# First gating layer of an eight-core decoder trunk: order of evictions, norms, weight loads and token loads changed, v accumulated chunk by chunk

## Chip, cores and metric

The kernel runs on the 8 cores of one Trainium2 chip, each with its own data. The metric is the time in device microseconds of the slowest core, as the median of several executions.

Engines, as the profile names them: PE is TensorE's matmul, PEld its weight load, DVE VectorE, ACT ScalarE, POOL GpSimd, SP SyncE. SP and POOL issue the loads used here.

## Reference, cut to what matters

Four layers; layers 0 and 2 are pooling and gating, 1 and 3 convolution, and a feed-forward part follows each.

```python
def pool_gate_layer(x, hist, p0, g_norm, w_in, pool_w, pool_scale, ln_g, ln_b, w_s, b_s, w_out):
    h = rmsnorm(x, g_norm)
    z = h @ w_in                                   # columns [a | u | v]
    a = z[..., :D_POOL]
    uv = jax.nn.gelu(z[..., D_POOL:], approximate=False)
    u, v = uv[..., :D_GMLP], uv[..., D_GMLP:]
    v = layernorm(v, ln_g, ln_b)
    pool_out, new_hist = multiscale_pool(a, hist, p0, pool_w, pool_scale)
    gate_out = u * chunk_spatial_gate(v, w_s, b_s)
    out = jnp.concatenate([pool_out, gate_out], axis=-1) @ w_out
    return x + out, new_hist, v
```

D_MODEL is 1024; a, u and v have 512 columns each. A core has one prompt of 2048 tokens and 64 sample tokens.

## The kernel before, in words

A core keeps its tokens as X, with features on partitions: 8 chunks of 128 features by 2112 tokens, cut into tiles 0 to 3 of 512 tokens and tile 4 of 64. A is the normalised bf16 copy that matmuls read, and it holds the squares while a norm is worked out. `ring` holds weights in four pages.

Each engine has a program of its own, written out by hand; engines meet in semaphores only (`normed`, `vgelu`, `summed` and so on), and each runs its instructions in the order written. That order is what the change is about.

The norm of a tile has five steps. ACT squares X in two halves (`act_squares`, L935). DVE adds the 8 chunks of squares to one in three adds (`dve_add_chunks`, L1186). PE sums over partitions with one matmul by ones (`pe_norm`, L641). ACT takes logarithm and exponential (`act_log` L950, `act_exp` L955, together `act_root`). DVE scales the 8 chunks (`dve_apply`, L1197). The table `AB_NORMS` says in which step T of a gating layer which norm is worked out: in layer 0, step 0 does that of tile 1, step 1 that of tile 2, step 2 those of tiles 3 and 4.

A gating layer runs its steps T over the five tiles. Order of PE in a step (`pe_ab`): v in four groups of 8 matmuls (`mm8`, L653), each with 128 tokens as weights and a wait for all 8 normalised chunks ahead; the a part, four groups (with four small matmuls of the pooled mix of tile T-1, L748, in its middle); the norm sums of `AB_NORMS`; the output projection of tile T-1 (64 matmuls, `proj`); the u part, four groups; in step 0 the sum of the gate weights (L800); the gate matmuls (L730). Each group takes the next of 8 PSUM banks in turn (`pe_take`) and waits for what freed it.

Order of ACT (`act_ab`): squares of the coming norm, which in layer 0 wait for that tile's tokens; evictions of v with GELU (L1033); a copies (L1052, in steps after the first with the pooled mix L1003 in the middle); logarithm and exponential for v's layer norm and for the coming norm (L1056, L950, L1062, L955); u with GELU (L1020).

Order of DVE (`dve_ab`): adds of the coming norm; statistics of v (L1362, L1364); v less its mean times its root (L1370); the scaled chunks of the coming norm and the additions of the projection to X (L1211), one and one; the pooled parts (`dve_ab_pooled`, L1339, which wait for the last u matmul, since they overwrite what u reads); in step 0 the gate constants (L1393); the gate work (`dve_ab_gate`, L1318 and L1323). The masks of the gate weights of layer 0 (`dve_ws`, L1175 and L1177) come ahead of the layer.

POOL adds up the windows of the pooling (L556, ten adds in a step) and issues weights. Its order at the start: v weights, a weights, u and pool weights, gate weights (`pool_ws`), output weights (`load_out`), first feed-forward weights (`load_w1`). SP issues tile 0 in two halves, small tables, and then the other tiles: tile 1 when the v weights have landed, tile 2 when the u weights have, tiles 3 and 4 at once.

Of the kernel before, what the change touches and what calls it, by code (L numbers as in the profile page):

```python
# [32 lines left out]
PC_GLB = 136  # L33
# [60 lines left out]
def write_program(tables):  # L94
# [194 lines left out]

    def late_norm(l):  # L290

        return AB_NORMS[l][4][0]
# [79 lines left out]
    def sp_program():  # L372
# [153 lines left out]
    def pool_ab(l):  # L526
# [3 lines left out]
        for T in range(5):  # L530
# [4 lines left out]
            for g in range(4):  # L535
# [12 lines left out]
                for step in range(g + 1):  # L548
                    sh = 1 << step
                    lo = 2 * sh - 1  # L550
                    dst = fin if step == g else bufs[step % 2]
                    if step:
                        POOL.wait_ge(*summed.at((l, T, g, step - 1)))
                    elif g:
                        POOL.wait_ge(*summed.at((l, T, g - 1)))
                    POOL.e.tensor_tensor(out=sl(dst, lo, L), in0=sl(cur, lo, L), in1=sl(cur, lo - sh, L - sh), op=ALU.add  # L556
                                         ).then_inc(*summed.up((l, T, g, step) if step < g else (l, T, g)))
                    cur = dst
            if T < 3:
                POOL.wait_ge(*summed.at((l, T, 3)))  # L560
                POOL.e.tensor_copy(a_ext[:, :, 0:15], a_ext[:, :, 512:527]).then_inc(*halo.up((l, T + 1)))
# [190 lines left out]
    def pe_ab(l):  # L752
# [26 lines left out]
        for T in range(5):  # L779
            t = TILES[T]  # L780
            PE.wait_ge(*normed.at(("a", l, T, 7)))
            PE.wait_ge(*d_w[VA][0].at((l, "va")))
            m = min(t.n, 128)
            for k2 in range(t.n // 128 or 1):
                b = pe_take(("v", l, T, k2), vgelu, (l, T, k2))
                mm8(psum[:m, b, :], lambda k: at(T)[:, k, k2 * 128:k2 * 128 + m],
                    lambda k: w_v[:, k, :]).then_inc(*vacc.up((l, T, k2)))
            PE.wait_ge(*d_w[VA][1].at((l, "va")))
            four(aacc, "a", acopied, T, w_a, T > 0)
            if T < 4:  # L790
                for key in AB_NORMS[l][T]:
                    pe_norm(key)
                if T:
                    proj(T - 1)
            PE.wait_ge(*d_w[U][0].at((l, "u")))
            four(uacc, "u", ugelu, T, w_u)
            if T == 0:
                PE.wait_ge(*ready.at(("ws", l)))
                b = pe_take(("rs", l), ready, ("cst", l))
                PE.e.matmul(psum[:, b, :], lhsT=ones_b[:], rhs=wmT.rearrange("p h t -> p (h t)"), start=True, stop=True  # L800
                            ).then_inc(*rsum.up(l))
# [204 lines left out]
    def act_ab(l):  # L1006
# [15 lines left out]
        for T in range(5):  # L1022
            t, keys = TILES[T], AB_NORMS[l][T]
            m, ns = min(t.n, 128), t.n // 128 or 1
            if T < 4:
# [32 lines left out]
            if T < 4:  # L1058
# [4 lines left out]
            if T < 4:  # L1063
# [95 lines left out]
    def dve_program():  # L1159
# [7 lines left out]
        dve_ws(0)  # L1167
# [182 lines left out]
    def dve_ab(l):  # L1350
        i = l // 2
        for T in range(5):
            t, keys = TILES[T], AB_NORMS[l][T]
            m, ns = min(t.n, 128), t.n // 128 or 1
            if T < 4:
# [9 lines left out]
            DVE.wait_ge(*vstat.at((l, T, ns - 1)))  # L1365
            DVE.wait_ge(*vroot.at((l, T)))
# [15 lines left out]
            for o in range(8):  # L1382
                if T < 4:
# [5 lines left out]
            if T == 0:  # L1389
                DVE.wait_ge(*rsum.at(l))  # L1390
                DVE.wait_ge(*d_abp.at(l))
                for hd in range(4):
                    DVE.e.scalar_tensor_tensor(out=Cst[:, hd, :], in0=psum[:, banks.of["rs", l], 128 * hd:128 * hd + 128],  # L1393
                                               scalar=pc(PC_GLB + 4 * i + hd), in1=Cst[:, hd, :], op0=ALU.mult, op1=ALU.add
                                               ).then_inc(*ready.up(("cst", l, hd) if hd < 3 else ("cst", l)))
# [253 lines left out]
```

## Time and profile before

| | us |
|---|---|
| median of 3 runs | 2775.97 (2774.93 to 2776.18) |
| profiled execution | 2798.42 |
| its span (slowest core, core 4) | 2797.4 |
| core 0 of the same execution | 2774.4 |
| PE busy | 2671.8 (96%) |
| DVE busy | 1550.2 (55%) |
| ACT busy | 827.8 (30%) |
| POOL busy | 229.6 (8%) |

The page's table of engines gives busy time and share of the span. An engine other than PE may stand idle for long without cost. So the timeline is read for where PE stands idle, and for what it waits there. A line number often is that of a helper (L653 is every group of 8 matmuls), so a row is told by its place and its tensors. In the timeline, a row gives start and length, and in brackets the idle time ahead of it and what ended that.

### The profile page before, as it was taken

Reading aid. Unit: us, or ns where it says so; the run is one execution under the profiler, and the core shown is the slowest. Engines: PE = TensorE matmul, PEld = TensorE weight load, DVE = VectorE, ACT = ScalarE, POOL = GpSimd, SP = SyncE. Lnnn points to the kernel's source line nnn. Section 1 sums busy time; section 2 is a strip of 40 time slices with the busy share of each in tenths; the row PEclk is TensorE's granted clock in tenths of the full one; section 3 lists DMA queues with packets and bytes.
Section 4 is the critical chain, followed back from the end, with each engine's and each line's share of the span. In section 5 each row is a group of like instructions: output and inputs, shape, how many; then the busy total and the mean of one; then the engine's idle time right before and its main releaser. Section 6 shows DMA issues by size and latency. Waiting matters only on the chain.

```text
span 2797.4 us, 48686 instructions; the slowest of 8 cores (2769.4 to 2797.4 us)
## 1 busy us (share of the span) xinstructions
PE 2671.8 (96%) x19281; PEld 1263.0 (45%) x19281; DVE 1550.2 (55%) x2392; ACT 827.8 (30%) x1210; POOL 229.6 (8%) x217
## 2 busy tenths in 40 slices
PE   4999999999997999999999999999999899999997
PEld 1444444444553444444444444444455344444443
DVE  3666543447668764433567754433665786444346
ACT  3433112123237521121244321121321753111123
POOL 2211000001002100000022200000010120000000
PEclk8789999999999999999999999999999999999998
DMA  9207213040022604123040534123100280214003
GB/s 197 49 12 123 30 32 51 11 78 3 8 43 37 103 1 61 25 37 48 1 61 1 84 51 61 20 41 61 18 10 3 47 121 1 31 30 61 1 16 110
DMA packets 100990, 124.27 MB, mean 44 GB/s; under 512 B 25920, under 2 KB 65472, under 8 KB 100416
## 3 DMA queue, kind: packets, MB, share of 16 engines
q0 software_dynamic: 69008, 95.50, 23.0%
q1 hardware_dynamic: 31760, 25.66, 3.6%
q8 instruction: 158, 2.59, 0.4%
q14 instruction: 64, 0.52, 0.1%
HBM read 206.62 MB, written 14.15 MB: 79 GB/s over the span
## 4 chain that ended last, share of the span: by engine, by line
PE 88%; DVE 5%; issue 2%; ACT 2%; DMA 1%; DVEq 0%; ACTq 0%; SPq 0%; POOLq 0%
PE psum L653 73%; PE psum L825 8%; PE psum L896 4%; PE psum L860 3%; DVE A L1197 1%; DVE A L1186 1%; DMA X<-xT 1%; DMA ring<-ab_w_in 0%; ACT work L970 0%; DVE X L1197 0%; ACT A L1122 0%; PE psum L641 0%; ACT work L1111 0%; DVE A L1456 0%; ACT A L1118 0%
## 5 line engine op out<-in xcount | busy, mean ns | idle before, releaser
L653 PE MATMUL psum<-A,ring 128*128 128x512 bf16 (+1 forms) x6656 | 1196.0, 341 | 8.8 <-DVE A L1323 6.1
L653 PE MATMUL psum<-work,ring 128*128 128x512 bf16 (+1 forms) x5120 | 927.3, 342 | 0.0
L653 PEld LDWEIGHTS psum<-A,ring 128*128 128x128 bf16 x6656 | 552.9, 99 | 631.3 <-issue 84.6
L970 ACT ACTIVATE work<-psum 128x512 f32<-128x512 f32 x528 | 315.1, 597 | 1386.6 <-PE psum L653 1374.6
L1211 DVE TENSOR_TENSOR X<-psum,X 128x512 f32<-128x512 f32 x660 | 451.3, 689 | 406.7 <-PE psum L653 388.8
L1241 DVE TENSOR_TENSOR work<-psum,work 128x512 bf16<-128x512 f32 x528 | 362.5, 691 | 550.1 <-ACT work L970 549.8
L653 PEld LDWEIGHTS psum<-work,ring 128*128 128x128 bf16 x5120 | 431.8, 98 | 482.8
L825 PE MATMUL psum<-A,ring 128*32 128x512 bf16 x4096 | 223.2, 381 | 3.1 <-DVE A L1197 3.1
L1197 DVE SCALAR_TENSOR_TENSOR A<-X,pcols_sb,n_rt 128x512 bf16<-128x512 f32 x252 | 189.7, 775 | 15.3 <-ACT n_rt L955 15.3
L825 PEld LDWEIGHTS psum<-A,ring 128*32 128x32 bf16 x4096 | 119.8, 97 | 105.9 <-issue 5.5
L935 ACT ACTIVATE A<-X 128x2048 bf16<-128x2048 f32 (+1 forms) x77 | 132.9, 1753 | 69.7 <-DVE X L1211 38.0
L444 POOL DMA_DIRECT2D ring<-ffn_w x48 | 42.7, 893 | 1048.6 <-PE psum L653 984.3
L860 PE MATMUL psum<-ring,work 128*32 128x507 bf16 (+8 forms) x2176 | 126.2, 386 | 0.0
L896 PE MATMUL psum<-work 128*128 128x512 bf16 x512 | 112.5, 379 | 0.2
L1186 DVE TENSOR_TENSOR A<-A 128x2048 bf16<-128x2048 bf16 (+1 forms) x129 | 88.5, 687 | 36.4 <-ACT A L935 27.1
L1079 ACT ACTIVATE work<-psum 128x512 f32<-128x512 f32 x64 | 38.0, 598 | 181.5 <-PE psum L825 181.5
L653 PE MATMUL psum<-ring,A 128*128 128x512 bf16 (+1 forms) x272 | 71.1, 426 | 19.1 <-DVE A L1197 13.1
L1432 DVE TENSOR_TENSOR ring<-psum,work 128x512 bf16<-128x512 f32 x64 | 44.2, 691 | 77.6 <-PE psum L825 73.9
L860 PEld LDWEIGHTS psum<-ring,work 128*32 128x32 bf16 x2176 | 57.1, 98 | 66.1 <-issue 16.8
L896 PEld LDWEIGHTS psum<-work 128*128 128x128 bf16 x512 | 49.8, 98 | 61.5 <-issue 2.0
L556 POOL TENSOR_TENSOR work<-work 128x526 f32<-128x526 f32 (+7 forms) x70 | 72.5, 1036 | 18.7 <-ACT work L1052 10.6
L1370 DVE TENSOR_SCALAR work<-work 128x512 bf16<-128x512 f32 (+1 forms) x34 | 36.2, 1120 | 44.7 <-ACT work L1062 44.7
(126 smaller groups left out, 1050.6 us busy)
## 6 DMA issues: line engine op xcount, KB each, us to landing
ring<-ffn_w POOLq DMA_DIRECT2D x32, 1024.0 KB, 16.7
ring<-ffn_w POOLq DMA_DIRECT2D x16, 2048.0 KB, 16.6
ring<-c_w_pw POOLq DMA_DIRECT2D x4, 2048.0 KB, 17.3
yT<-X SPq DMA_DIRECT2D x8, 1024.0 KB, 4.2
ring<-ab_w_in POOLq DMA_DIRECT2D x6, 1024.0 KB, 14.3
X<-xT SPq DMA_DIRECT2D x3, 2048.0 KB, 24.3
ring<-ab_w_out POOLq DMA_DIRECT2D x2, 2048.0 KB, 33.4
work<-c_w_pw POOLq DMA_DIRECT2D x2, 2048.0 KB, 17.7
```

Source lines behind the costliest of these rows:

```text
L556: POOL.e.tensor_tensor(out=sl(dst, lo, L), in0=sl(cur, lo, L), in1=sl(cur, lo - sh, L - sh), op=ALU.add).then_inc(*summed.up((l, T, g, ste ...
L653: ins = PE.e.matmul(out, lhsT=lhs(k), rhs=rhs(k), start=(k == 0), stop=(k == 7), skip_group_check=True)
L825: ins = PE.e.matmul(parts(psum[32 * q:32 * q + 32, b, :]), lhsT=w[:, k, 32 * blk:32 * blk + 32], rhs=phase(q, k), start=(k == 0), stop=(k ...
L860: ins = PE.e.matmul(psum[32 * j:32 * j + 32, b, d:512], lhsT=dg[:, 9 * j + d, :], rhs=gluP[:, 4 * c + j, 0:512 - d], start=(d == 0), stop= ...
L896: ins = PE.e.matmul(psum[:, b, :], lhsT=pw2[:, k, o * 128:(o + 1) * 128], rhs=sil[r % 2][:, k, :], start=(k == 0), stop=(k == 7), skip_gro ...
L935: ACT.e.activation(out=norm_sq(key, lo, hi), in_=xphase(key[2], lo, hi) if phased(key) else X[:, lo:hi, t.x0:t.x0 + t.n], func=AF.Square). ...
L970: ACT.e.activation(out=rbs[n % 2], in_=psum[:, banks.of["h", l, q, ti, j], :], func=AF.Relu).then_inc(*relued.up((l, q, ti, j)))
L1186: DVE.e.tensor_tensor(out=norm_sq(key, 0, w), in0=norm_sq(key, 0, w), in1=norm_sq(key, w, 2 * w), op=ALU.add).then_inc(*added.up(key + (w, ...
L1197: DVE.e.scalar_tensor_tensor(out=out, in0=x, scalar=pc(norm_gain(key) + c), in1=r, op0=ALU.mult, op1=ALU.mult).then_inc(*normed.up(key + ( ...
L1211: DVE.e.tensor_tensor(out=x, in0=ps, in1=x, op=ALU.add).then_inc(*xnew.up(key))
L1241: DVE.e.tensor_tensor(out=hb[:, j, :] if ti < 4 else hb[:, :, :NS], in0=psum[:, banks.of["h", l, q, ti, j], :] if ti < 4 else smp(psum[:, ...
L1432: DVE.e.tensor_tensor(out=gluP[:, blk, :], in0=ps, in1=sg, op=ALU.mult).then_inc(*glu.up((l, blk)))
```

## The change

In layer 0, steps 0 and 1 (`first_tiles`):

- PE accumulates v chunk by chunk in four banks at once, each chunk after its own scaled chunk, with one wait less ahead (`v_by_chunks`). The norm sum comes behind the u part (and behind the sum of the gate weights in step 0), no longer ahead of it.
- ACT evicts v first; the squares of the coming norm stand behind v's exponential and ahead of u, its logarithm and exponential behind u.
- DVE does the adds of the coming norm and its 8 scaled chunks behind the pooled parts and ahead of the gate work; in step 0 the gate constants lie between the two.
- The masks of the gate weights stand behind v's statistics.

In layer 2 the sum of the gate weights and the gate constants come first in the layer on PE and DVE.

Loads: gate weights go ahead of the a weights. `load_out` is issued behind POOL's adds of step 0, `load_w1` behind those of step 1. SP issues tile 1 when the a weights have landed, and each later tile when the one ahead of it has.

```diff
+    def first_tiles(l, T):
+        return l == 0 and T < 2
@@ sp_program
             if t == 1:
-                SP.wait_ge(*d_w[VA][0].at((0, "va")))
-            if t == 2:
-                SP.wait_ge(*d_w[U][0].at((0, "u")))
+                SP.wait_ge(*d_w[VA][1].at((0, "va")))
+            else:
+                SP.wait_ge(*d_x[t].at("x"))
@@ pool_program
         load_va(0, 0)
+        pool_ws(0)
         load_va(0, 1)
         load_u(0)
-        pool_ws(0)
-        load_out(0)
-        load_w1(0, 0)
@@ pool_ab, behind the adds of a step
+            if l == 0 and T == 0:
+                load_out(0)
+            if l == 0 and T == 1:
+                load_w1(0, 0)
@@ pe_ab
+        def v_by_chunks(T):
+            PE.wait_ge(*d_w[VA][0].at((l, "va")))
+            b4 = [pe_take(("v", l, T, k2), vgelu, (l, T, k2)) for k2 in range(4)]
+            for k in range(8):
+                PE.wait_ge(*normed.at(("a", l, T, k)))
+                for k2 in range(4):
+                    ins = PE.e.matmul(psum[:, b4[k2], :], lhsT=at(T)[:, k, k2 * 128:k2 * 128 + 128], rhs=w_v[:, k, :],
+                                      start=(k == 0), stop=(k == 7), skip_group_check=True)
+                    if k == 7:
+                        ins.then_inc(*vacc.up((l, T, k2)))
...
         for T in range(5):
+            if T == 0 and l:
+                gate_sums()
+            if first_tiles(l, T):
+                v_by_chunks(T)
+            else:
+                v_by_groups(T)
             PE.wait_ge(*d_w[VA][1].at((l, "va")))
             four(aacc, "a", acopied, T, w_a, T > 0)
             if T < 4:
-                for key in AB_NORMS[l][T]:
-                    pe_norm(key)
+                if not first_tiles(l, T):
+                    for key in AB_NORMS[l][T]:
+                        pe_norm(key)
                 if T:
                     proj(T - 1)
             PE.wait_ge(*d_w[U][0].at((l, "u")))
             four(uacc, "u", ugelu, T, w_u)
-            if T == 0:
-                PE.wait_ge(*ready.at(("ws", l)))
...
+            if T == 0 and l == 0:
+                gate_sums()
+            if first_tiles(l, T):
+                for key in AB_NORMS[l][T]:
+                    pe_norm(key)
@@ act_ab
-            if T < 4:
+            if first_tiles(l, T):
+                act_squares(keys[0], 0)
+                act_squares(keys[0], 1)
+                gelu_u(T)
+                act_root(keys[0])
+            elif T < 4:
@@ dve_ab
+            if T == 0 and l:
+                gate_constants()
...
             DVE.wait_ge(*vstat.at((l, T, ns - 1)))
+            if l == 0 and T == 0:
+                dve_ws(0)
+                DVE.wait_ge(*ready.at(("ws", 0)))
...
             dve_ab_pooled(l, T)
-            if T == 0:
-                DVE.wait_ge(*rsum.at(l))
-                DVE.wait_ge(*d_abp.at(l))
...
+            if first_tiles(l, T):
+                dve_add_chunks(keys[0])
+                if T == 0:
+                    gate_constants()
+                for o in range(8):
+                    dve_apply(keys[0], o)
             if T < 4:
                 dve_ab_gate(l, T)
```

## Rows read from the trace of the kernel before

**Rows 1.** Cores: span and mean granted TensorE clock of each.

```profile
core 0: 2774.4 us, clock 0.987
...
core 4: 2797.4 us, clock 0.979
```

**Rows 2.** Waits of PE, core 0, 0 to 110 us: total, times, longest.

```profile
PE psum L653 <- DVE A L1197: 13.7, 2, 7.3
```

**Rows 3.** Timeline, core 0, 0 to 60: start, us, engine, line, out<-in, count, idle before.

```profile
13.35 0.95 POOL L444 DMA_DIRECT2D ring<-ab_w_out  x1
...
16.36 0.58 PE L641 MATMUL psum<-A,ones_b 128*128 128x512 bf16 x1 [16.36 <-DVE A L1186]
...
18.56 5.39 DVE L1197 SCALAR_TENSOR_TENSOR A<-X,pcols_sb,n_rt 128x512 bf16<-128x512 f32 x8 [2.34 <-ACT n_rt L955]
...
22.02 40.25 SPq L384 DMA_DIRECT2D X<-xT  x4
...
24.20 8.54 PE L653 MATMUL psum<-ring,A 128*128 128x512 bf16 x32 [7.25 <-DVE A L1197]
...
32.57 7.07 PE L653 MATMUL psum<-A,ring 128*128 128x512 bf16 x31
...
42.26 3.71 ACT L935 ACTIVATE A<-X 128x2048 bf16<-128x2048 f32 x2 [23.81 <-DMA X<-xT]
...
46.76 2.54 DVE L1186 TENSOR_TENSOR A<-A 128x2048 bf16<-128x2048 bf16 x3
...
49.21 3.86 ACT L1052 ACTIVATE work<-psum 128x512 f32<-128x512 f32 x4
...
49.82 9.39 PE L653 MATMUL psum<-A,ring 128*128 128x512 bf16 x32
...
50.47 1.06 POOL L556 TENSOR_TENSOR ring<-work 128x526 f32<-128x526 f32 x1 [33.71 <-ACT work L1052]
...
53.09 1.28 ACT L1056 ACT_TABLE_LOAD   x1
...
55.46 4.78 DVE L1370 TENSOR_SCALAR work<-work 128x512 bf16<-128x512 f32 x4 [2.58 <-ACT work L1062]
```

**Rows 4.** Timeline, core 0, 60 to 110.

```profile
62.97 0.50 POOL L561 COPY work<-work 128x60 f32<-128x60 f32 x1
...
67.27 0.68 DVE L1339 SCALAR_TENSOR_TENSOR A<-ring,work 128x512 bf16<-128x512 f32 x1
...
67.98 8.64 PE L653 MATMUL psum<-ring,A 128*128 128x512 bf16 x31 [6.43 <-DVE A L1197]
...
72.21 1.13 DVE L1393 SCALAR_TENSOR_TENSOR work<-psum,pcols_sb,work 128x128 f32<-128x128 f32 x4
...
73.44 0.75 DVE L1318 SCALAR_TENSOR_TENSOR work<-psum,pcols_sb,work 128x512 f32<-128x512 f32 x1
...
85.52 20.88 PE L653 MATMUL psum<-A,ring 128*128 128x512 bf16 x94
...
106.24 1.06 PE L730 MATMUL psum<-work 128*128 128x128 bf16 x16
...
106.65 1.90 DVE L1339 SCALAR_TENSOR_TENSOR A<-ring,work 128x512 bf16<-128x512 f32 x3 [2.13 <-PE psum L653]
```

**Rows 5.** Timeline, core 0, 105 to 150.

```profile
107.13 7.07 PE L653 MATMUL psum<-ring,A 128*128 128x512 bf16 x31
```

**Rows 6.** Stretches, core 0: length, busy of engines, PE clock, DMA, GB/s.

```profile
68.00:72.00 4.00, 4.00 (x11) 1.48 (x11) 3.31 (x10) 2.67 (x3) 0.00 (x0) 0.55 1.07 220
```

**Rows 7.** DMA, core 0: queue q0 in 16 to 22; one issue, us to landing.

```profile
q0 software_dynamic: 1024, 1.03, 117.9%
...
ring<-ab_w_out POOLq DMA_DIRECT2D x1, 2048.0 KB, 51.1
```

**Rows 8.** Timeline, core 0, 1416 to 1475 (layer 2, tile 1).

```profile
1431.14 3.57 PE L653 MATMUL psum<-ring,A 128*128 128x512 bf16 x8 [5.97 <-DVE work L1393]
...
1434.50 4.81 PE L653 MATMUL psum<-A,ring 128*128 128x512 bf16 x16
```

More of the change, by code:

```diff
@@ L777, in proj, with gate_sums, v_by_groups @@
                 pe_norm(key)
-        for T in range(5):
-            t = TILES[T]
+        def gate_sums():
+            PE.wait_ge(*ready.at(("ws", l)))
+            b = pe_take(("rs", l), ready, ("cst", l))
+            PE.e.matmul(psum[:, b, :], lhsT=ones_b[:], rhs=wmT.rearrange("p h t -> p (h t)"), start=True, stop=True
+                        ).then_inc(*rsum.up(l))
+        def v_by_chunks(T):
[8 more added lines that the diff above has]
+                        ins.then_inc(*vacc.up((l, T, k2)))
+        def v_by_groups(T):
             PE.wait_ge(*normed.at(("a", l, T, 7)))
             PE.wait_ge(*d_w[VA][0].at((l, "va")))
-            m = min(t.n, 128)
-            for k2 in range(t.n // 128 or 1):
+            m = min(TILES[T].n, 128)
+            for k2 in range(TILES[T].n // 128 or 1):
                 b = pe_take(("v", l, T, k2), vgelu, (l, T, k2))
@@ L787, in pe_ab @@
                     lambda k: w_v[:, k, :]).then_inc(*vacc.up((l, T, k2)))
+        for T in range(5):
+            if T == 0 and l:
[4 more added lines that the diff above has]
+                v_by_groups(T)
             PE.wait_ge(*d_w[VA][1].at((l, "va")))
@@ L1024, in act_ab @@
             m, ns = min(t.n, 128), t.n // 128 or 1
-            if T < 4:
+            if T < 4 and not first_tiles(l, T):
                 for key in keys:
@@ L1057, in act_ab @@
                              ).then_inc(*vlog.up((l, T)))
-            if T < 4:
+            if T < 4 and not first_tiles(l, T):
                 for key in keys:
@@ L1166, in dve_program @@
             dve_apply(("a", 0, 0), c)
-        dve_ws(0)
         for l in range(DEPTH):
@@ L1351, in dve_ab, with gate_constants @@
         i = l // 2
+        def gate_constants():
+            DVE.wait_ge(*rsum.at(l))
+            DVE.wait_ge(*d_abp.at(l))
+            for hd in range(4):
+                DVE.e.scalar_tensor_tensor(out=Cst[:, hd, :], in0=psum[:, banks.of["rs", l], 128 * hd:128 * hd + 128],
+                                           scalar=pc(PC_GLB + 4 * i + hd), in1=Cst[:, hd, :], op0=ALU.mult, op1=ALU.add
+                                           ).then_inc(*ready.up(("cst", l, hd) if hd < 3 else ("cst", l)))
         for T in range(5):
@@ L1354, in dve_ab @@
             m, ns = min(t.n, 128), t.n // 128 or 1
-            if T < 4:
+            if T == 0 and l:
+                gate_constants()
+            if T < 4 and not first_tiles(l, T):
                 for key in keys:
@@ L1382, in dve_ab @@
             for o in range(8):
-                if T < 4:
+                if T < 4 and not first_tiles(l, T):
                     for key in keys:
```

8 lines of the change are left out of this document (removed).

## The prediction, made before the changed kernel ran

> **What bounds the kernel now.** I read the spans of the cores first [rows 1]. The slowest core of the profiled execution, core 4, spans 2797.4 us at a granted clock of 0.979, and the execution took 2798.42 us, so 1.0 us lies around the span. That is 22.5 us above the median of 2775.97. Core 0 (2774.4 us, clock 0.987) is the slowest of the undisturbed ones; with 1.0 around it, it gives 2775.4, which is 0.6 under the median. All working below is on core 0 and is carried over to the median as a difference. The page's table of engines says that TensorE (PE) is busy 96% of the span, so only PE's idle stretches can be won or lost. PE's waits up to 110 us [rows 2] show the first kind of stall that the change touches, 13.7 us in two waits for normalised tokens. I then followed the timeline of the first two tiles [rows 3, 4].
>
> Before: v of tile 0 starts at 24.20, the a part at 32.57, and PE is out of work from about 39.6 (32.57 plus 7.07), the second kind. The next instruction in its order is the norm sum of tile 1, whose tokens land only at 42.26; the u part runs from 49.82; v of tile 1 starts at 67.98. From there to the gate of tile 1 at 106.24 and to v of tile 2 at 107.13 PE hardly waits, since the norm of tile 2 lies beside the output projection of tile 0. A third stall lies in layer 2: PE waits 5.97 us for the gate constants [rows 8].
>
> **The change, part by part (core 0).**
>
> *Opening of tile 0.* The old order waits for all 8 chunks of VectorE's (DVE's) normalisation (18.56 plus 5.39). By chunks, v needs chunk 0 and the v weights. Those land at 22.0, for SyncE (SP) issues tokens of tile 1 on their landing, at 22.02 [rows 3]. So v starts at 22.0, 2.2 earlier; the number of matmuls is the same. It takes 8.4 (24.20 to 32.57), the a part 7.1: 30.4 and 37.5. The a and u weights must be there. Weights alone move 1.03 MB in 6 us [rows 7]: 1.16 MB behind v's (a part and the gate weights, which the change puts ahead of it) take 6.8, with landing about 29 to 30; u's 1 MB 6 more, about 36 to 37. My estimate is that neither is waited for, by a margin under 1 us. u runs 37.5 to 44.7: at full clock, because the idle stretch ahead of it is gone (before it took 9.39 after one [rows 3]). The sum of gate weights behind u costs nothing new, it has only been moved behind it.
>
> *DVE and ScalarE (ACT) on tile 0.* ACT now evicts v at once: a table load 1.28 after v's end, four evictions of 0.5, then four a copies, which took 3.86 without a wait; here they follow PE, so the last ends at 38.9. From a table load to the normalised v took 55.46 - 53.09 = 2.4, of which a norm's logarithm (0.5), now gone: DVE's four subtractions start at 40.8 and take 4.78 (45.6). The masks of the gate weights (1.1) lie in DVE's idle time ahead of that, as the weights land early. The pooled parts start when DVE is free (u ended at 44.7), and take 72.21 - 67.27 = 4.9: 50.5. Squares of tile 1 take 3.71 on ACT [rows 3] and are ready by then if the tokens land before 46.8. They are now issued at the a weights' landing, 8 us later than before (30 for 22), but have only u's weights beside them where they had more; before they took 20.2, here I take 13: 43. The later token tiles and load_out move behind POOL's sums of tile 0.
>
> *Norm of tile 1, now bare.* Adds 2.54 (53.0), sum 0.15 on. From that sum to the first scaled chunk it took 18.56 - 16.36 = 2.2; now a table load of 1.28 comes in, as ACT has just evicted u: 56.7. One chunk and the hand-over to PE are 0.9 (5.39 / 8 and 24.20 less 23.95): v of tile 1 starts at 57.6, against 67.98, **10.4 us earlier**. The gate constants (1.13 [rows 4]) lie between the adds and the first scaled chunk, under ACT's part. The gate matmuls of tile 0 wait behind the norm sum on PE, but in idle time. DVE's gate work (4 by 1.7) comes behind the 8 scaled chunks, ends about 69 and is wanted by the projection at 75.
>
> *Tile 1 on PE.* From v to the gate it took 106.24 - 67.98 = 38.3 [rows 4], with 0.7 of waiting at a norm sum that is no longer there: 37.6, to 95.2. Chunked v hands its four results over together and needs a table load before the evictions; DVE and the banks behind it still meet the next matmuls (two bank releases are due within about 1 us), I add 0.1: 95.3.
>
> *Norm of tile 2, now bare as well.* This is the price. Its squares are early, but DVE's adds now stand behind the pooled parts of tile 1, which wait for the last u matmul. The chain is: 0.4 to DVE's start (106.65 less 106.24), pooled parts 2.4, adds 2.54, hand-over 0.15, sum to scaled chunk with table load 3.5, all 8 chunks 5.39 (v of tile 2 is not chunked, it waits for chunk 7), hand-over 0.25: 14.6. v of tile 2 starts at 109.9, against 107.13: **2.8 us later**. And it starts after an idle stretch. v of tile 1 did so and took 8.64, with a granted clock of 0.55 in 68 to 72 [rows 4, 6], mostly the 1.2 GHz level; v of tile 2 took 7.07 [rows 5]. That adds 1.6. PE leaves v of tile 2 **4.4 us later** than before, and since it has next to no idle time behind that, the loss stays. Bounds: 0 and 3 for the clock in the whole opening, and 0 to 1.2 off for the subtractions if the POOL sums beside them end sooner.
>
> *Layer 2.* The sum of the gate weights and the constants move to its start. Before, v's fourth group of tile 1 took the bank that those constants free, and PE stood 5.97 us until 1431.14 [rows 8]. This stall goes: 24 matmuls were done at 1425.2, the rest end at 1426.9. Next late is the bank of the a part's first group, freed by the first gate instruction of DVE; it ran 0.75 [rows 4] from the constants' end, to about 1431.85, and now comes 1.13 earlier and frees the bank at 1430.7. So an idle stretch of 3.9 remains. If the clock falls as after 5.97, sixteen a matmuls take about 6.4 (24 took 8.0 from 1431.14; at the 1.2 GHz level 0.43 each, then 0.22), to 1437.1; before they ended at about 1439.2: gain 2.0. If it doesn't fall, the fourth gate bank is the limit and the gain is 3.4. I take 2.0, as 5.97 is the nearest row. At the layer's start the moved DVE work (1.13) and one matmul lie ahead of statistics that are wanted only after the a copies.
>
> Sum: 4.4 - 2.0 = +2.4. From the profiled 2775.4 that is 2777.8; from the median, **2778.4**, a slow-down under 0.1%. Bounds of these terms: about 2774 to 2781.
>
> **Rivals.**
>
> *Output weights late (slower).* load_out was issued at 13.35 [rows 3] and landed 51.1 later, 64.4 [rows 7]. It now stands behind POOL's ten sums of tile 0, which took 50.47 to 62.97 [rows 3, 4] and will run about 34 to 46.5. The projection wants the weights at 57.6 + 17.5 = 75. Alone, 2 MB need 12 us by the rate above; beside tokens the same transfer got its data from about 44 to 64.4, 20 us, which makes 68. From 27 us on PE waits for it one for one, and token tiles 2 to 4 now fall in just this stretch. At 5 us late: 2783.4. Chance 0.13.
>
> *Tokens of tile 1 or u's weights late.* If the tokens take 20.2 again from 30 on, they land at 50.2, squares end at 53.9 in place of 50.5: 3.4 more, 2781.8. It decides from a landing at 46.8. For it: the issue is 8 us later. Against it: less is queued beside them. Chance 0.14.
>
> *The opening's gain is kept (faster).* If the norm of tile 2 stayed covered, 10.4 + 2.0 would be won: 2763.6. The order of DVE's instructions speaks against it: nothing of that norm's adds can start before the last u matmul. It holds only if I misread that order or a wait. Chance 0.07.
>
> *A table switch costs twice what its row shows.* Two switches are now bare. In the trace the load at 53.09 starts 0.02 behind the last copy (49.21 + 3.86) and lasts 1.28, with nothing before it. If something in it only hides there and each cost 1.28 more, the time is 2.6 more, 2781.0. Chance 0.03. The Trainium skill ("ScalarE: Activation LUTs", section "What ACT_TABLE_LOAD costs") gives a drain of about 1.38 us beside the 1.28 us of each switch; this trace shows the load alone.
>
> **How the numbers follow.** Forecast as worked out 0.60; the rivals 0.13, 0.14, 0.07, 0.03; 0.03 for smaller gains below 2770. A measurement of this kernel tells about 0.2% (5.6 us) from no change, so faster is below 2770.4 and slower above 2781.5. Faster: the third rival and most of the rest, 0.09. Slower: most of the first, half of the second, and the forecast's upper tail, 0.26. Same: 0.65. The range takes in the bounds, the second rival and half of the first at its upper end: 2771 to 2785.
>
> **What would show it.** Right: v of tile 0 at 22.0 and of tile 1 near 57.6; DVE idle until the last u matmul of tile 1, then pooled parts, adds, table load, eight chunks in a row, and v of tile 2 near 110 with a low clock; no wait for L1393's counterpart in layer 2, but one of about 4 for the first gate instruction. Wrong: PE waiting for ab_w_out ahead of the projection; ACT's squares of tile 1 waiting beyond 47; v of tile 2 within 1 us of the last u matmul.

## The result, and the profile after

The changed kernel takes 2782.6 us (median of 6 executions, 2781.48 to 2785.25), the kernel before in the same series 2775.2 (8 executions). That is **7.3 us slower**; the ratio is 1.0027, with a 95% interval of 1.0016 to 1.0039. In some executions a part of the cores runs at a lower granted clock; times here are medians over the executions in which the eight cores end within 15 us of each other, and where two cores of a profiled execution end over 20 us behind the rest, these two are left out of its figures.

The page of the profiled execution (2782.78 us), its head and table of engines, and under it the view of the cores:

```profile
span 2781.7 us, 48707 instructions; the slowest of 8 cores (2777.8 to 2781.7 us)
...
PE 2655.5 (95%) x19281; PEld 1261.3 (45%) x19281; DVE 1551.2 (56%) x2392; ACT 832.6 (30%) x1214; POOL 229.8 (8%) x217
```

```profile
core 0: 2779.0 us, clock 0.985
...
core 4: 2781.7 us, clock 0.984
```

PE's work is the same in count; what grew is time in which it stands. ACT has four instructions more, the table loads. Against [rows 1] core 0 is 4.6 us longer, and it is no longer the core that sets the end. Timeline of core 0, the rows that answer to [rows 3 to 5]:

```profile
21.11 9.23 PE L798 MATMUL psum<-ring,A 128*128 128x512 bf16 x32 [2.75 <-DMA ring<-ab_w_in]
...
30.18 7.07 PE L659 MATMUL psum<-A,ring 128*128 128x512 bf16 x31
...
38.51 7.07 PE L659 MATMUL psum<-A,ring 128*128 128x512 bf16 x32 [1.26 <-DMA ring<-ab_w_in]
...
40.45 5.03 DVE L1420 TENSOR_SCALAR work<-work 128x512 bf16<-128x512 f32 x4 [2.18 <-ACT work L1094]
...
45.83 1.33 DVE L1375 SCALAR_TENSOR_TENSOR A<-ring,work 128x512 bf16<-128x512 f32 x1 [0.34 <-PE psum L659]
...
51.62 2.55 DVE L1222 TENSOR_TENSOR A<-A 128x2048 bf16<-128x2048 bf16 x3
...
54.32 0.59 PE L647 MATMUL psum<-A,ones_b 128*128 128x512 bf16 x1 [8.53 <-DVE A L1222]
...
57.85 5.39 DVE L1233 SCALAR_TENSOR_TENSOR A<-X,pcols_sb,n_rt 128x512 bf16<-128x512 f32 x8 [2.64 <-ACT n_rt L987]
59.13 8.81 PE L798 MATMUL psum<-ring,A 128*128 128x512 bf16 x31 [2.51 <-DVE A L1233]
...
96.68 1.90 DVE L1375 SCALAR_TENSOR_TENSOR A<-ring,work 128x512 bf16<-128x512 f32 x3 [6.36 <-PE psum L659]
...
101.78 0.59 PE L647 MATMUL psum<-A,ones_b 128*128 128x512 bf16 x1 [5.36 <-DVE A L1222]
...
105.32 5.39 DVE L1233 SCALAR_TENSOR_TENSOR A<-X,pcols_sb,n_rt 128x512 bf16<-128x512 f32 x8 [3.69 <-ACT n_rt L987]
...
110.96 8.69 PE L659 MATMUL psum<-ring,A 128*128 128x512 bf16 x31 [6.89 <-DVE A L1233]
```

The reader is to see three things. v of tile 1 (59.13) starts 8.85 earlier than in [rows 4]. Ahead of v of tile 2 (110.96) the norm stands bare: two idle stretches, 5.36 and 6.89, where [rows 5] had none, and 8.69 for the same matmuls that took 7.07. And the a and u weights now hold PE up (1.26 here).

The change wins and loses in four places. Each is measured between marks in PE's timeline, on core 4 after, which is the slowest, and on core 0 before, the core that the prediction works on. First PE's timeline of core 4 after, then of core 0 before:

```profile
32.12 7.07 PE L659 MATMUL psum<-A,ring 128*128 128x512 bf16 x32 [1.54 <-DMA ring<-ab_w_in]
40.35 7.07 PE L659 MATMUL psum<-A,ring 128*128 128x512 bf16 x32 [1.16 <-DMA ring<-ab_w_in]
...
683.53 0.52 PE L655 MATMUL psum<-A,ones_b 128*128 128x512 bf16 x1
...
798.22 2.12 PE L892 MATMUL psum<-ring,work 128*32 128x512 bf16 x36
...
2037.85 0.38 PE L655 MATMUL psum<-A,ones_b 128*128 128x512 bf16 x1
2038.07 3.06 PE L659 MATMUL psum<-A,ring 128*128 128x64 bf16 x64
2042.04 1.47 PE L857 MATMUL psum<-A,ring 128*32 128x512 bf16 x12 [0.91 <-DVE A L1233]
```

```profile
675.64 0.52 PE L649 MATMUL psum<-A,ones_b 128*128 128x512 bf16 x1 [2.62 <-DVE A L1282]
...
790.33 1.91 PE L860 MATMUL psum<-ring,work 128*32 128x512 bf16 x32
...
2032.16 0.38 PE L649 MATMUL psum<-A,ones_b 128*128 128x512 bf16 x1 [2.45 <-DVE A L1282]
2032.37 2.03 PE L653 MATMUL psum<-A,ring 128*128 128x64 bf16 x64
2036.35 1.91 PE L825 MATMUL psum<-A,ring 128*32 128x512 bf16 x32 [1.95 <-DVE A L1197]
```

| stretch | before, core 0 | after, core 4 | difference |
|---|---|---|---|
| start to the norm of layer 1 (layer 0 and its feed-forward part) | 675.6 | 683.5 | +7.9 |
| layer 1's norm to its first convolution (L860, L892) | 114.7 | 114.7 | 0 |
| from there over the rest of layer 1 and over layer 2 to the norm of layer 3 | 1241.8 | 1239.6 | -2.2 |
| layer 3's norm to its last convolution | 196.9 | 198.5 | +1.6 |
| rest of the span | 545.3 | 545.3 | 0 |
| span | 2774.4 | 2781.7 | +7.3 |

(Each figure is rounded, so a column can miss its span by 0.1.) The third row holds the move in layer 2. Its timeline on core 0, against [rows 8]:

```profile
1425.45 6.85 PE L659 MATMUL psum<-ring,A 128*128 128x512 bf16 x31
...
1436.24 6.47 PE L659 MATMUL psum<-A,ring 128*128 128x512 bf16 x16 [3.94 <-DVE work L1354]
...
1442.55 1.03 PE L754 MATMUL psum<-A,ring 128*128 128x512 bf16 x3
```

The wait of 5.97 for the gate constants is gone, one of 3.94 for the first gate instruction stands in its place.

The fourth row is a granted clock. The norm of layer 3 is followed by 64 small matmuls and then by the first projection (L825, L857). The view of stretches, 10 us from the norm of layer 3 on, core 0 before and core 4 after; the columns are those of [rows 6]:

```profile
2032.20:2042.20 10.00, 8.05 (x177) 5.26 (x180) 8.13 (x14) 3.20 (x4) 0.06 (x1) 1.00 0.21 33
```

```profile
2037.90:2047.90 10.00, 9.09 (x146) 5.72 (x148) 8.13 (x14) 3.20 (x4) 0.05 (x1) 0.66 0.22 31
```

The instructions are the same, and so is the idle time ahead: 2.45 before, and after 2.24 in front of the first of the two norm sums, which starts 0.21 ahead of the row shown. But the clock is 0.66 for 1.00, and the 64 small matmuls take 3.06 for 2.03. That part costs nothing: the wait for the first scaled chunk behind them shrinks from 1.95 to 0.91, and the projection starts 4.19 behind the norm in both. The 1.6 comes from the projection itself, which still begins at the lower clock (shown under "All undone"). All eight cores show the lower clock, while before none did.

### The profile page after: what moved, and what is told of

Read it like the earlier page. It is cut to its first block, busy times and chain, and to the rows that moved or that the text cites. A ratio compares the mean times of both kernels' runs of the same rounds, so it can differ in the third digit from the quotient of the medians.

```text
span 2781.7 us, 48707 instructions; the slowest of 8 cores (2777.8 to 2781.7 us)
## 1 busy us (share of the span) xinstructions
PE 2655.5 (95%) x19281; PEld 1261.3 (45%) x19281; DVE 1551.2 (56%) x2392; ACT 832.6 (30%) x1214; POOL 229.8 (8%) x217
## 3 DMA queue, kind: packets, MB, share of 16 engines
q8 instruction: 158, 2.59, 0.4%
## 4 chain that ended last, share of the span: by engine, by line
PE 87%; DVE 6%; issue 3%; ACT 2%; DMA 1%; DVEq 0%; POOL 0%; ACTq 0%; POOLq 0%
PE psum L659 72%; PE psum L857 8%; PE psum L928 4%; PE psum L892 2%; DVE A L1222 1%; DVE A L1233 1%; DMA ring<-ab_w_in 1%; ACT A L1159 1%; ACT work L1002 0%; DVE X L1233 0%; PE psum L647 0%; DVE A L1375 0%; ACT work L1148 0%; PE psum L798 0%; DVE A L1503 0%
## 5 line engine op out<-in xcount | busy, mean ns | idle before, releaser
L659 PE MATMUL psum<-A,ring 128*128 128x512 bf16 (+1 forms) x6656 | 1180.9, 338 | 14.9 <-DVE work L1354 6.4
L857 PE MATMUL psum<-A,ring 128*32 128x512 bf16 x4096 | 223.1, 381 | 1.3 <-DVE A L1233 1.3
L857 PEld LDWEIGHTS psum<-A,ring 128*32 128x32 bf16 x4096 | 119.8, 97 | 103.9 <-issue 3.5
L892 PE MATMUL psum<-ring,work 128*32 128x507 bf16 (+8 forms) x2176 | 126.8, 387 | 0.0
L892 PEld LDWEIGHTS psum<-ring,work 128*32 128x32 bf16 x2176 | 57.2, 98 | 66.9 <-issue 18.1
L558 POOL TENSOR_TENSOR work<-work 128x526 f32<-128x526 f32 (+7 forms) x70 | 72.6, 1037 | 18.2 <-ACT work L1084 9.9
L647 PE MATMUL psum<-A,ones_b 128*128 128x512 bf16 (+1 forms) x43 | 15.3, 359 | 47.8 <-DVE A L1222 47.8
```

The source lines that it names most:

```text
L659: ins = PE.e.matmul(out, lhsT=lhs(k), rhs=rhs(k), start=(k == 0), stop=(k == 7), skip_group_check=True)
L857: ins = PE.e.matmul(parts(psum[32 * q:32 * q + 32, b, :]), lhsT=w[:, k, 32 * blk:32 * blk + 32], rhs=phase(q, k), start=(k == 0), stop=(k ...
L892: ins = PE.e.matmul(psum[32 * j:32 * j + 32, b, d:512], lhsT=dg[:, 9 * j + d, :], rhs=gluP[:, 4 * c + j, 0:512 - d], start=(d == 0), stop= ...
```

## The experiments

Twelve kernels, in three series; each has its own executions of the kernel before beside it. The second column gives the median, then the number of executions and their lowest and highest. The executions of before beside them number 19, 15 and 22 and lie between 2774.4 and 2777.2. In the table, v1 and v2 are the starts of v of tiles 1 and 2, "layer 0 end" is the start of layer 1's norm (L655 above). These come from PE's timelines of the profiled executions; "median core" is the median over the cores.

| kernel | us (executions) | before beside it | difference | v1, median core | v2, median core | layer 0 end, median and slowest |
|---|---|---|---|---|---|---|
| before | | | 0 | 66.5 | 105.3 | 673.3, 675.6 |
| changed | 2782.6 (6: 2781.5 to 2785.3) | 2775.2 | +7.3 | 59.5 | 111.3 | 681.3, 683.5 |
| e0_all_undone | 2776.1 (5: 2774.2 to 2776.8) | 2775.7 | +0.4 | 66.9 | 106.1 | 674.3, 677.6 |
| e1_step0_only | 2771.3 (8: 2770.7 to 2773.7) | 2775.5 | -4.3 | 64.6 | 102.6 | 670.5, 672.4 |
| e10_step1_only | 2796.0 (1) | 2775.5 | +20.5 | 72.7 | 125 | 695.4, 695.8 |
| e2_no_layer2 | 2786.7 (6: 2784.8 to 2788.1) | 2775.5 | +11.2 | 59.7 | 112.1 | 682.2, 684.9 |
| e3_layer2_only | 2774.5 (8: 2773.7 to 2775.4) | 2775.5 | -1.0 | 66.6 | 105.8 | 673.8, 676.0 |
| e4_old_loads | 2786.8 (8: 2785.4 to 2788.1) | 2775.9 | +10.9 | 63.6 | 115.1 | 685.1, 687.4 |
| e6_v2_chunks | 2781.2 (7: 2779.5 to 2783.6) | 2775.9 | +5.3 | 59.1 | 106.4 | 677.8, 682.8 |
| e8_v1_chunks | 2767.2 (10: 2765.3 to 2769.5) | 2775.9 | -8.7 | 59.8 | 97.9 | 666.0, 667.6 |
| e7_adds_early | 2765.2 (6: 2763.0 to 2765.5) | 2775.9 | -10.8 | 57.8 | 96.8 | 664.4, 668.1 |
| e5_filled | 2779.2 (4: 2778.0 to 2784.6) | 2775.7 | +3.5 | 59.8 | 111.5 | 679.1, 680.6 |
| e11_gate_w_late | 2785.5 (8: 2783.9 to 2786.4) | 2775.7 | +9.8 | 62.0 | 114.1 | 684.2, 687.0 |
| e12_e7_gate_w_late | 2763.9 (10: 2763.2 to 2765.9) | 2775.7 | -11.8 | 59.1 | 97.8 | 665.3, 666.0 |

The time of e10_step1_only rests on one execution; in its profiled execution, another one, six cores end at 2790.3 to 2794.5, which agrees with it.

**Tile 1's half without tile 2's.**

```diff
-        return l == 0 and T < 2
+        return l == 0 and T < 1
```

> The changed kernel with step 1 of layer 0 as before: the norm of tile 2 lies beside the projection of tile 0 again, v of tile 1 by groups; all else (loads, step 0, layer 2) as in the changed kernel. Theory (the norm of tile 2 stands bare behind u): v of tile 2 follows the gate of tile 1 by 0.9 us instead of about 14.7 us behind the last u matmul, and runs at full clock, 7.1 instead of 8.7. Layer 0 ends about 14 us earlier than in the changed kernel: 2782.7 - 14 = 2768.7, ratio to before 0.9975. Rival (the loss comes from the loads: tokens of tile 1 and u's weights late): the step 1 order is free, time stays near 2781, ratio 1.002.

Timeline of PE, core 0:

```profile
65.36 9.62 PE L659 MATMUL psum<-ring,A 128*128 128x512 bf16 x31 [7.26 <-DVE A L1233]
...
103.52 1.06 PE L736 MATMUL psum<-work 128*128 128x128 bf16 x16
104.42 7.07 PE L659 MATMUL psum<-ring,A 128*128 128x512 bf16 x31
```

v of tile 2 stands right behind the gate again, at full clock, as in [rows 4, 5]. The gain against the changed kernel is 11.6 us and not the 14 expected, since this edit also put v of tile 1 back to groups: it waits for the eighth chunk (7.26) instead of the first.

**The same with v of tile 1 by chunks**, which makes norm and v of tile 2 the only difference from the changed kernel.

```diff
-            if first_tiles(l, T):
+            if l == 0 and T < 2:
                 v_by_chunks(T)
```

> The kernel with the norm of tile 1 behind u of tile 0 but that of tile 2 where it was before (the run of that half alone took about 2770.7 with v of both tiles by groups), and now v of tile 1 by chunks, as in the changed kernel. Theory: v of tile 1 starts at 59 to 60.5 instead of 65.4 (behind the first chunk, not the eighth), and with the matmuls waiting chunk by chunk 3.5 to 5 us come back: 2766 to 2767.5. Rival (chunk by chunk the matmuls run colder and end with the eighth chunk anyway): under 1.5 us, 2769 to 2771.

2767.2, as the theory had it. v of tile 1 starts 4.8 earlier than in the run above, at 59.8 on the median core, and the time is 4.4 less. So **the bare norm of tile 2 alone costs the changed kernel 16.0 us** (+7.3 less -8.7): the layer ends 15.3 later on the median core, of which the start of v of tile 2 (111.3 for 97.9) is 13.4 and most of the rest the clock in that v (8.5 to 10.0 on the eight cores for 7.07).

**Tile 2's half without tile 1's**, with the old loads and without the move in layer 2.

```diff
-        return l == 0 and T < 2
+        return l == 0 and T == 1
```

> The kernel before with only step 1 of layer 0 changed (norm of tile 2 behind u on PE, ACT and DVE, v of tile 1 by chunks); loads, step 0 and layer 2 as before. Theory: the bare chain costs 14.6 - 0.7 = 13.9 us and the clock 1.6, v by chunks gives back about 4 us, as v of tile 1 starts behind the first scaled chunk and not the eighth: +11.5, 2787.5, ratio 1.004. Rival (loads): within 3 us of before, ratio below 1.001.

Timeline of PE and of DVE, core 0:

```profile
72.79 9.40 PE L796 MATMUL psum<-ring,A 128*128 128x512 bf16 x31 [12.24 <-DVE work L1390]
...
116.04 0.59 PE L645 MATMUL psum<-A,ones_b 128*128 128x512 bf16 x1 [5.36 <-DVE A L1219]
...
125.22 8.98 PE L657 MATMUL psum<-ring,A 128*128 128x512 bf16 x31 [6.89 <-DVE A L1230]
```

```profile
58.99 7.18 DVE L1230 SCALAR_TENSOR_TENSOR A<-X,pcols_sb,n_rt 128x512 bf16<-128x512 f32 x8
...
71.03 1.13 DVE L1390 SCALAR_TENSOR_TENSOR work<-psum,pcols_sb,work 128x128 f32<-128x128 f32 x4
```

The bare norm is the same to the hundredth (5.36 and 6.89). But 20.5 came instead of 11.5, from a cost that neither theory had. v by chunks takes four banks at once, and one of them is freed only by the gate constants (L1390), which in this order stand behind the scaled chunks and the pooled parts: all of v waits 12.24, although its scaled chunks are written from 59 to 66.2. In the changed kernel the constants lie ahead of the scaled chunks, and this wait doesn't arise.

**The move in layer 2, undone and alone.** The diffs put `gate_sums` and `gate_constants` of layer 2 back behind u and the pooled parts, and leave only that move.

```diff
-            if T == 0 and l:
-                gate_sums()
...
-            if T == 0 and l:
-                gate_constants()
```

> The changed kernel with layer 2 as before (sum of gate weights and gate constants at the end of step 0). Theory: the wait of 6.0 us in v of tile 1 in layer 2 is back in place of one of 3.9, 2.0 to 2.9 us more in layer 2. Open is what layer 3 does: its first projection ran 1.7 us longer in the changed kernel, at a lower granted clock. If the layer-2 move causes that, it goes, and the time is +0.3 to +1.2 (2783.5); if it hangs on the time at which layer 3 is met, anything between: +0.3 to +2.9.

> The kernel before with only the layer 2 part of the change. Theory: 2.0 to 2.9 us less in layer 2, and the rest as before: 2773, ratio 0.9991. If the layer-2 move also lowers the clock at layer 3's start: 1.7 of it is lost again, 2774.8, ratio 0.9998.

Timelines of PE, core 0, without the move and with it alone:

```profile
1437.95 3.57 PE L659 MATMUL psum<-ring,A 128*128 128x512 bf16 x8 [5.98 <-DVE work L1391]
```

```profile
1430.59 6.11 PE L657 MATMUL psum<-A,ring 128*128 128x512 bf16 x16 [3.94 <-DVE work L1353]
```

The wait of 5.98 is back without the move; with it alone 3.94 stands there. On the median core the stretch over layer 2 takes 1241.2 before and 1238.7 with the move alone, 1242.1 in the changed kernel without the move and 1239.5 with it: 2.5 and 2.6 less. The time of the kernel with the move alone falls by 1.0 only, as the clock at the norm of layer 3 takes 1.7 back (198.7 there, on a kernel in which layer 0 is as before); this 1.0 is hardly clear of the noise (2773.7 to 2775.4, beside 2774.4 to 2776.9). Without the move the time is 3.9 above the changed kernel, more than the 0.3 to 2.9 expected: the stretch has 2.6 of it, and in the profiled execution layer 0 ends 0.9 to 1.4 later, for which the edit gives no reason.

**The old order of loads.**

```diff
-                SP.wait_ge(*d_w[VA][1].at((0, "va")))
+                SP.wait_ge(*d_w[VA][0].at((0, "va")))
...
         load_u(0)
+        pool_ws(0)
+        load_out(0)
+        load_w1(0, 0)
```

> The changed kernel with the order of its loads undone alone: output and first up weights are issued from GpSimd ahead of the gate weights again, the u weights behind the first a weights, and the tokens behind the x of their tile. Theory (the new order of the loads pays in layer 0): in the changed kernel the u weights are waited for until 38.5 us and the gate weights let VectorE start the pooled parts at 45.8; in the old order both land later by what the weights put ahead of them take, u weights by 2 to 4 us, and all behind them moves with it: v of tile 1 at 61 to 65 instead of 59.1 and 2785 to 2788. Rival (the queues are full in either order): v of tile 1 within 1 us of 59.1, and 2781.7 to 2783.7.

What ran is the order of the kernel before, as in the diff: the gate weights behind the u weights and ahead of the output weights, the tokens of tile 1 behind the v weights and those of tile 2 behind the u weights.

```profile
40.48 9.69 PE L657 MATMUL psum<-A,ring 128*128 128x512 bf16 x32 [3.73 <-DMA ring<-ab_w_in]
...
62.70 8.83 PE L796 MATMUL psum<-ring,A 128*128 128x512 bf16 x32 [2.13 <-DVE A L1231]
```

In PE's timeline of core 0 u waits 3.73 for its weights (3.3 to 5.3 over the cores, 1.0 to 1.9 with the new loads), and takes 9.69 where it took 7.07. v of tile 1 starts 4.1 later on the median core: 3.6 us slower than the changed kernel, within the expectation. The new order of loads pays.

**v of tile 2 by chunks too.**

```diff
-            if first_tiles(l, T):
+            if l == 0 and T < 3:
                 v_by_chunks(T)
```

> The changed kernel with v of tile 2 by chunks too, as tiles 0 and 1 have it: four banks at once, each of their matmuls as its chunk of the scaled tile is written. Theory (what tile 2 lost is the bare chain of its norm, of which 6.9 us lie between the sum of squares and the eighth chunk): v of tile 2 starts behind the first chunk, at about 106.5 instead of 111.0 on core 0, the eighth chunk ends where it did, and what is left behind it is a quarter of the last groups: 3 to 4.5 us back, 2778 to 2779.5. Rival (the same four banks are not free, or the matmuls wait for each chunk as long): under 1.5 us back, 2781 to 2783.

Timeline of PE, core 6, the slowest of this run:

```profile
22.59 9.52 PE L798 MATMUL psum<-ring,A 128*128 128x512 bf16 x32 [4.12 <-DMA ring<-ab_w_in]
34.70 15.50 PE L659 MATMUL psum<-A,ring 128*128 128x512 bf16 x64 [2.59 <-DMA ring<-ab_w_in]
...
64.24 9.18 PE L798 MATMUL psum<-ring,A 128*128 128x512 bf16 x32 [2.13 <-DVE A L1233]
```

On the median core v of tile 2 starts 4.9 earlier and layer 0 ends 3.5 earlier, as the theory wants. The time is only 2.0 better where 3 to 4.5 were expected, with ranges that overlap (2779.5 to 2783.6 and 2781.5 to 2785.3). In the profiled execution core 6 waited 4.12 and 2.59 for weights and kept 0.7 of the gain. From here on each run is to be read by two numbers, the median core and the slowest.

**Filler matmuls in the bare stretch**, 22 ahead of the norm sum of tile 2 and 28 ahead of v of tile 2; their results are never used.

```diff
+            filled = l == 0 and T == 2
+            if filled:
+                b = pe_take(("v", l, T, 0), vgelu, (l, T, 0))
+                fill(b, 28)
```

> The changed kernel with matmuls whose results are never used in TensorE's bare stretch around the norm of tile 2: 22 ahead of its sum, 28 ahead of v of tile 2, into banks that are taken at that place anyway, each 512 columns as the real ones. Theory (8.69 us for v of tile 2 instead of 7.07 is the clock that fell while TensorE waited): the bare stretches 5.36 and 6.89 us are mostly full, v of tile 2 starts where it did (110 to 112, relative to the sum of squares 8.8 to 9.2 later) and takes 7.0 to 7.3, so 1.4 to 1.7 us come back: about 2781. Rival (the 8.69 are the matmuls waiting for their chunks or their banks): still 8.5 to 8.8, 2782 to 2783.

```profile
103.43 6.21 PE L809 MATMUL psum<-ring,ones_b 128*128 128x512 bf16 x28
111.16 7.07 PE L663 MATMUL psum<-ring,A 128*128 128x512 bf16 x32 [1.53 <-DVE A L1246]
```

The changed kernel, core 0, in the first 4 us of v of tile 2, with the columns of [rows 6]:

```profile
111.00:115.00 4.00, 4.00 (x12) 1.46 (x13) 3.27 (x6) 0.39 (x1) 0.00 (x0) 0.59 0.02 4
```

v of tile 2 starts where it did and takes 7.07 on all eight cores. So the 1.6 us were the clock, which is 0.59 behind the bare stretch. The median of four executions is 3.8 us better than the changed kernel; as they reach from 2778.0 to 2784.6, that says little of how much came back. In the profiled execution layer 0 ends 2.2 earlier on the median core, and layer 3 took 197 instead of 198.6 on five of the eight cores.

**Additions of the squares of tile 1 between the pooled parts of tile 0**, on top of e8_v1_chunks.

```diff
+                dve_ab_pooled(l, T, (0,))
+                dve_add_chunks(keys[0])
+                dve_ab_pooled(l, T, (1, 2, 3))
+                gate_constants()
```

> The run with v of tile 1 by chunks and the norm of tile 2 in its old place, and in VectorE's list the three additions of the squares of tile 1 put ahead of three of the four pooled parts of tile 0, and the gate constants behind them. Theory (the norm of tile 1 is bare and waits for VectorE, which has 5.8 us of pooled parts ahead of its additions): the additions start 3 to 4 us earlier, at about 47.5, unless the squares (that end about 47) hold them; v of tile 1 starts 2 to 3.5 us earlier than in that run, less what z of tile 0's pooled parts then cost behind it: 1.5 to 3 us back, 2763.5 to 2765.5. Rival (the gate matmuls of tile 0, which want all four pooled parts, then hold TensorE ahead of v of tile 1): the same time as that run within 1 us.

```profile
48.15 2.55 DVE L1222 TENSOR_TENSOR A<-A 128x2048 bf16<-128x2048 bf16 x3
...
56.24 8.76 PE L798 MATMUL psum<-ring,A 128*128 128x512 bf16 x32 [3.10 <-DVE A L1233]
```

The additions start at 48.15 for 51.62. The median core has v of tile 1 at 57.8, 2.0 earlier, and 2.0 us come back (2765.2). That these are the same 2.0 is not shown: on the slowest core of the profiled execution layer 0 ends 0.5 later than in the run it is compared with (668.1 for 667.6), since that core waited 4.13 for its a weights, and layer 3 took 1.7 less on it.

**Gate weights loaded behind the u weights**, in the changed kernel and in the quickest one.

```diff
-        pool_ws(0)
         load_va(0, 1)
         load_u(0)
+        pool_ws(0)
```

> The changed kernel with one load moved: the two transfers of the gate weights (160 KB) behind the second a weights and the u weights instead of ahead of them. Theory (a and u of tile 0 wait 0.2 to 2.6 us for weights because the queue of GpSimd has these 160 KB ahead of them): both waits shrink by about 0.6 to 1.2 us on each core, VectorE meets the masks' data in time or up to 2 us late behind its statistics of v of tile 0 (it asks for them at 35.7 and has until 37.7, when z needs to start): 2781 to 2782. Rival (the transfers share the engines with the tokens of tile 1 and land when they land): the waits stay within 0.3 us, 2782.2 to 2783.2; if the masks are late by more than 2 us, v of tile 1 is 1 to 3 us later and 2784 to 2786.

> The quickest run so far (norm of tile 1 behind u of tile 0, its additions between the pooled parts, norm of tile 2 in its old place, v of tiles 0 and 1 by chunks; 2765.1) with the gate weights loaded behind the u weights. As in the run of that move alone: 2763.5 to 2764.5 if the weights' waits go, 2765 if they don't, 2766 to 2768 if the masks come late.

Timelines of the changed kernel with this edit, core 0, PE and DVE:

```profile
28.99 13.98 PE L659 MATMUL psum<-A,ring 128*128 128x512 bf16 x64
```

```profile
43.20 1.11 DVE L1211 TENSOR_TENSOR work<-work 128x512 bf16<-128x512 bf16 x1 [8.95 <-DMA work<-wsTs]
...
52.97 2.55 DVE L1222 TENSOR_TENSOR A<-A 128x2048 bf16<-128x2048 bf16 x3
```

The waits for a and u weights are gone on every core, but the masks get their data at 43.20, 8.95 us after VectorE asks for it, and hold all behind them: 2.5 us slower. In the quickest kernel the same lateness makes the median core 0.9 later at the end of layer 0, and the time does not get worse. The cores' ends of layer 0 lie within 1.6 us (664.4 to 666.0) where they had 6.5 (661.6 to 668.1): DVE waits on every core for one transfer that lands at 43.4 to 45.1. The spans of the other executions bear this out in part: they lie 3.8 us apart from core to core, median of ten, where e7_adds_early has 5.9, median of six. Whether time is won by it is not shown: beside their own executions of before the two kernels differ by 1.0, and their ranges (2763.2 to 2765.9, 2763.0 to 2765.5) cover each other. Together they are the fastest, 10.8 and 11.8 us below before.

**All undone.** `first_tiles` is switched off, and so are the moves in layer 2 and in the loads.

> The changed kernel's source with every part switched off, so that the program is that of before: a second look at it. Theory on the stretch from the norm of layer 3 to its last convolution (196.9 us at clock 1.00 on all cores of before, 198.6 at 0.79 on all of after, and both kinds within one run of others): it is not a matter of the change, so here too it comes out as either of the two kinds, core by core, 2775 to 2777. Rival (an order or length of work in the changed kernel brings the cold start of that stretch): 196.9 on all cores again.

2776.1, and layer 3 takes 196.9 at a clock of 1.00 on all eight cores again. The rival holds, so far as two profiles can say. What costs the 1.6 shows in the stretch from 5 to 10 us behind the norm of layer 3, in which PE works on the projection. The changed kernel, core 0 (norm at 2035.1), and e12_e7_gate_w_late, core 0 (norm at 2017.9), where layer 3 takes 197.0:

```profile
2040.10:2045.10 5.00, 5.00 (x73) 2.40 (x69) 4.79 (x9) 0.07 (x1) 0.00 (x0) 0.73 0.00 0
```

```profile
2022.90:2027.90 5.00, 5.00 (x100) 2.77 (x92) 4.79 (x9) 0.13 (x1) 0.00 (x0) 1.00 0.01 3
```

In both the clock falls at the norm (0.59 and 0.66 in the 5 us ahead of these rows). In e12_e7_gate_w_late it is back when the projection starts, and the small matmuls' delay lies under their wait, so that nothing is lost; in the changed kernel it is not back, and 73 matmuls run where 100 do. The kinds found, with the clock of the 10 us from the norm on:

- 196.8 to 197.0 at 1.00: before, this run and e10_step1_only, every core.
- 198.5 to 198.8 at 0.66: the changed kernel and e11, every core; e3, e4 and e6, seven of eight.
- 198.5 to 198.6 at 0.83, with the small matmuls at their 2.03, so that the fall comes behind them: e2, every core; one core each of e3 and e6.
- 196.8 to 197.0 at 0.83, with the small matmuls longer: e12, every core; one core of e4.
- The second and the fourth kind among the cores of e1, e5, e7 and e8.

That it is the clock is shown; what in a program decides the kind is open. The move in layer 2 is not needed for the fall, as e2 has one without it, though a later one, and it is enough for it, as e3 has one with the move alone. The idle time just ahead is the same in all.

## Why the prediction was right or wrong

The forecast was 2778.4 in a range of 2771 to 2785, most likely no measurable change. The measured 2782.6 lies inside the range, but +7.3 instead of +2.4, and so just over the bound of 0.2% on the slower side, which had a chance of 0.26. The range reached up to 2785 for weights and tokens that come late; of that 1.3 us came, and the rest of the way was made by terms that the sum did not have, so that the number lies inside is in part luck. The sum went 2.4, then +1.0 on core 0 in layer 0, +2.5 because another core is the slowest, -0.2 from there to layer 3, +1.6 in layer 3: 7.3.

*Opening.* v of tile 0 was forecast at 22.0 and came at 21.11, but took 9.23 for 8.4; the a part was forecast at 30.4 and came at 30.18. **"My estimate is that neither is waited for, by a margin under 1 us" failed**: on core 0 u waited 1.26, on others a up to 2.08 and u up to 1.87.

*DVE on tile 0.* Subtractions were forecast at 40.8 and came at 40.45. The pooled parts took 5.8 instead of 4.9; the first of them ran 1.33 (0.68 in [rows 4]), in part beside POOL's sums. With u's wait this put v of tile 1 at 59.13 for 57.6: 8.85 earlier than before, not 10.4.

*Bare norm of tile 2.* From DVE's start behind the last u matmul to v of tile 2 the forecast's terms give 14.2; measured 14.3 (96.68 to 110.96). Clock 1.6 forecast, 8.69 less 7.07 measured, and shown by the filler run. Core 0 thus lost 5.4 in layer 0 (681.0 less 675.6) and not 4.4, all of the difference being upstream of this chain.

*Carrying core 0 over to the median.* **"All working below is on core 0" was the step that missed most.** Of the six cores whose figures are used, core 0 was the latest before, with v of tile 1 at 67.98; core 2 had it at 64.45. In the changed kernel v of tile 1 comes at 58.4 to 60.3 on all. So core 0 won 8.85 there and core 2 only 4.7, while each paid the same bare norm behind: layer 0 ends 8.0 later on the median core, 5.4 on core 0, and core 4 is the slowest. That core 0 was so late was chance: over the 56 executions of before beside the experiments every core is the slowest in 4 to 9 of them, core 0 in 4. Against the median of 66.5 the start of v of tile 1 gains 7.0. The forecast priced the change on the one core of one execution that happened to gain most.

*Layer 2.* Forecast 2.0: from the gate matmuls to the pooled mix of tile 1 it took 20.2 before (1418.93 to 1439.15) and 18.2 after (1424.34 to 1442.55), on core 0. The wait that replaces it, 3.94, was forecast at 3.9.

*Layer 3.* The sum had no term for it. It cost 1.6, at a clock that had not fallen there before.

*Rivals.* Output weights late: they were issued at 46.56 and took 23.6, so landed at 70.2, and the projection of tile 0 began behind the mix at 72.1 without a wait. That rival fell by 2 us. Tokens of tile 1 late: ACT's squares began at 43.81 and ended at 47.5, ahead of additions that start at 51.62; the other half of that rival, u's weights, came true at 1.3. The opening's gain kept: fell in the changed kernel, and is what e8_v1_chunks is, at 2767.2, 3.6 above the 2763.6 worked out for it; 2763.9 took the two further edits of e12_e7_gate_w_late. A table switch at twice its row: from norm sum to the first scaled chunk it takes 2.20 without a switch (16.36 to 18.56 in [rows 3]) and 3.53 with one (54.32 to 57.85), a difference of 1.33. The Trainium skill ("ScalarE: Activation LUTs", "What ACT_TABLE_LOAD costs") has 1.28 for the load and about 1.38 of drain, together about 2.66. Here only the load shows; by the sum of the Trainium skill the chain would have been 1.3 longer.

## What to carry to other kernels

Moving a norm out of the way of one idle stretch is worth it only where its new place has cover too. Tile 2's norm came out from under a projection, and that lost 16.0 us. Tile 1's went behind u into time in which PE stood anyway. With the rest of the change it won 8.7, but no run has this move by itself, and the parts that do have a run account for all of the gain, if they add up: v of tile 1 by chunks 4.4, the loads 3.6, layer 2 about 2.5, less up to 1.7 for layer 3. So no gain of tile 1's move itself is shown.

Where a program runs on several cores, which core is the latest can be chance of one execution. Price a change on the median core, and look at the slowest before and after as well.

A load that is moved late costs its wait (2.5 us in e11_gate_w_late). In e12_e7_gate_w_late it also made the cores end closer together, and nothing was lost; that it pays is not shown.

## What the runs showed of the hardware

A wait of 5.36 and one of 6.89 us on PE left a granted clock (0.59 in the first 4 us on core 0) that made the next 32 matmuls take 8.5 to 10.0 us on the eight cores for 7.07. With filler in both waits, and 1.5 us idle left, it was 7.07 on all eight. Transfers that are issued in the same order on each core landed over 2 us apart from core to core: the wait for the a weights ended at 29.84 on one core and at 32.14 on another, and PE waited 0 to 2.08 for them. Which core is the slowest changed from execution to execution. The clock at the start of layer 3 fell behind the same 2.2 to 2.5 us of idle time in some programs on all cores and in others on none. It cost 1.6 to 1.7 us where it was still low when the projection began, and nothing where it was back by then; none of the runs tells what decides it.
